# First expert weights split during routing, and the last tile in halves

## The diff under test

- ScalarE makes the high parts of the first four weight chunks one by one within routing, around its two exponentials, and GpSimd, not VectorE, makes their low parts.
- SyncE issues the four loads of block 1's gate and up chunks between the stores of the p rows; they came after all of them, and after the down chunks of block 0.
- TensorE runs the p product of tile 7 between the products of the two tables; it came after both.
- VectorE makes three of the overflow steps before it waits for the table products, and the other four after the slot table; the buffers `eb` and `eb2` have moved.
- For the last tile TensorE makes the left half of the gate product and then the right half, and tanh, gating, sum and store run once for each half.

```diff
@@ -185,15 +185,16 @@
         assert top[0] <= GFFN0, top[0] - GFFN0
         ovf8 = take(NE * 8)
         rel = take(NE)
+        eb2 = take(NOVF * NE)
         assert top[0] <= HB0
         top[0] = HB0
         Ph.append(take(NT * P))
         V[0] = take(NT * 2 * NBLK)
-        eb, eb2 = (mem[:, HB0 + i * NOVF * NE:HB0 + (i + 1) * NOVF * NE] for i in range(2))
         assert top[0] <= HT0
         top[0] = HT0
         oh = take(NT * NBLK)
         cmp16 = take(NOVF)
+        eb = take(NOVF * NE)
         assert top[0] <= TAIL
         top[0] = TAIL
         iota = take(P)
@@ -672,6 +673,10 @@
             for c in range(4):
                 sp.wait_ge(s_wlv, lo_count(J_OUT + c))
                 sp.dma_start(raw_view(c), expert_chunk(0, c)).then_inc(s_mraw[c], 16)
+            def load_expert_chunk(e, c, lo_before):
+                sp.wait_ge(s_mlv, lo_before)
+                sp.dma_start(raw_view(c), expert_chunk(e, c)).then_inc(s_mraw[c], 16)
+
             for n in range(2 * NT + 2, 3 * NT):
                 load_x(n)
                 t = n - 2 * NT - 2
@@ -684,19 +689,18 @@
                 if t + 2 < NT:
                     load_p(t + 2)
                 r = rows_of(t)
+                if t == NT - 3:
+                    load_expert_chunk(1, 1, job(0, 1) + 1)
                 sp.wait_ge(s_convs, 1 + 2 * (t - Q0) + 2)
                 sp.dma_start(Q[t * P:t * P + r], q_out[0:r]).then_inc(s_uos, 16)
+                if t in (Q0 + 1, NT - 3, NT - 2):
+                    c = {Q0 + 1: 0, NT - 3: 2, NT - 2: 3}[t]
+                    load_expert_chunk(1, c, job(0, c) + 1)
             sp.wait_ge(s_3p, NQ)
             sp.dma_start(raw_view(4), expert_chunk(0, 4)).then_inc(s_mraw[4], 16)
             sp.wait_ge(s_uos, 16 + 16 * NQ)
             sp.dma_start(raw_view(5), expert_chunk(0, 5)).then_inc(s_mraw[5], 16)
 
-            def load_expert_chunk(e, c, lo_before):
-                sp.wait_ge(s_mlv, lo_before)
-                sp.dma_start(raw_view(c), expert_chunk(e, c)).then_inc(s_mraw[c], 16)
-
-            for c in range(4):
-                load_expert_chunk(1, c, job(0, c) + 1)
             with sp.Fori(1, NE - 1) as e:
                 for c in range(6):
                     load_expert_chunk(e + 1 if c < 4 else e, c, 6 * e + (c + 1))
@@ -756,11 +760,14 @@
                     load_projected(t - 1)
                 if t >= 3:
                     q = t - 3
-                    r = rows_of(q)
-                    sp.wait_ge(s_3f, q + 1)
-                    dst = o["y_prompt"][0, q * P:(q + 1) * P] if q < TS else o["y_sample"][0]
-                    sp.dma_start(dst, fin[q % 2][0:r]).then_inc(s_out[q % 2], 16)
-            sp.wait_ge(s_out[0], 16 * 5)
+                    if q < TS:
+                        sp.wait_ge(s_3f, q + 1)
+                        sp.dma_start(o["y_prompt"][0, q * P:(q + 1) * P], fin[q % 2]).then_inc(s_out[q % 2], 16)
+            for h in range(2):
+                at = slice(h * C, (h + 1) * C)
+                sp.wait_ge(s_3f, NT + h)
+                sp.dma_start(o["y_sample"][0][:, at], fin[TS % 2][0:SAMPLE, at]).then_inc(s_out[TS % 2], 16)
+            sp.wait_ge(s_out[0], 16 * 6)
             sp.wait_ge(s_out[1], 16 * 4)
 
 
@@ -874,6 +881,11 @@
                 pool.wait_ge(s_h, t)
                 rstd(r1, ss1, 1.0 / D, s_hr, t + 1)
 
+            for c in range(4):
+                pool.wait_ge(s_mhi, c + 1)
+                at = slice(c * CH, (c + 1) * CH)
+                lo_part(nc.gpsimd, whl[:, 1, at], whl[:, 0, at], raw[c]).then_inc(s_mlv, 3 if c == 3 else 1)
+
             def col(table, v):
                 return table[:, v:v + 1] if isinstance(v, int) else table[:, bass.ds(v, 1)]
 
@@ -1203,21 +1215,26 @@
                         act.wait_ge(s_hr, t)
                     square_sum(R[:, t, :], junk_of(x1_junk, D), ss1, s_hs)
 
-            act.wait_ge(s_rta, 1)
-            nc.scalar.activation(eqc, dc, ACT.Exp).then_inc(s_rta, 1)
-            p_turned(2)
-            projected(0)
-            act.wait_ge(s_rta, 3)
-            nc.scalar.activation(e2, mt, ACT.Exp).then_inc(s_rta, 1)
-            p_turned(3)
-            projected(1)
-
-
             def expert_hi(J, slot, c, arrived, used, jobs=1):
                 act.wait_ge(s_mraw[c], arrived)
                 if used is not None:
                     act.wait_ge(s_use, used)
                 nc.scalar.activation(whl[:, 0, slot * CH:(slot + 1) * CH], raw[c], ACT.Copy).then_inc(s_mhi, jobs)
+
+            act.wait_ge(s_w, NT)
+            expert_hi(0, 0, 0, 16, None)
+            act.wait_ge(s_rta, 1)
+            nc.scalar.activation(eqc, dc, ACT.Exp).then_inc(s_rta, 1)
+            expert_hi(1, 1, 1, 16, None)
+            p_turned(2)
+            projected(0)
+            act.wait_ge(s_rta, 3)
+            nc.scalar.activation(e2, mt, ACT.Exp).then_inc(s_rta, 1)
+            expert_hi(2, 2, 2, 16, None)
+            p_turned(3)
+            projected(1)
+            expert_hi(3, 3, 3, 16, None, 3)
+
 
             def slots_hi(b, count):
                 act.wait_ge(s_xst, count)
@@ -1242,15 +1259,11 @@
                     act.wait_ge(s_idx, indexed)
                 nc.scalar.activation(y[:, 0:C], bank(5), ACT.Copy, scale=w_cur[b]).then_inc(s_y0, 1)
 
-            act.wait_ge(s_w, NT)
-            for c in range(4):
-                expert_hi(c, c, c, 16, None, 3 if c == 3 else 1)
-                if c < 2:
-                    p_turned(c + 4)
-                if c < 3:
-                    projected(c + 2)
+            for i in range(2, NQ):
+                if i + 2 < NQ:
+                    p_turned(i + 2)
+                projected(i)
             slots_hi(0, 1)
-            projected(NQ - 1)
             slots_hi(1, 2)
             gate_tanh(2, None)
             act.wait_ge(s_idx0, 4)
@@ -1328,9 +1341,10 @@
                     x2_hi(t + 1)
                 if t + 3 < NT:
                     x2_square(t + 3)
-            act.wait_ge(s_3g, NT)
             act.wait_ge(s_3f, NT - 2)
-            nc.scalar.activation(tg[(NT - 1) % 2], banks2(2 + 2 * ((NT - 1) % 2)), ACT.Tanh, scale=0.5).then_inc(s_3th, 1)
+            for h in range(2):
+                act.wait_ge(s_3g, NT + h)
+                nc.scalar.activation(tg[TS % 2][:, h * C:(h + 1) * C], bank(2 + 2 * (TS % 2) + h), ACT.Tanh, scale=0.5).then_inc(s_3th, 1)
 
 
         @block.vector
@@ -1754,6 +1768,15 @@
                 chain(tt(Vv[:, :, 0, :], r3(oh, NBLK), over(idk[k], NBLK), ALU.mult))
                 nc.vector.tensor_tensor(Vv[:, :, 1, :], r3(oh, NBLK), over(wk[k], NBLK), ALU.mult).then_inc(s_rt, 1)
 
+            def expert_lo(J, slot, c, jobs=1):
+                dve.wait_ge(s_mhi, J + 1)
+                at = slice(slot * CH, (slot + 1) * CH)
+                lo_part(nc.vector, whl[:, 1, at], whl[:, 0, at], raw[c]).then_inc(s_mlv, jobs)
+
+            j16 = over(iota[:, 0:NOVF], NE)
+            chain(tt(r3(eb, NE), rowof(start, NOVF), j16, ALU.is_le))
+            chain(tt(r3(eb2, NE), rowof(end, NOVF), j16, ALU.is_gt))
+            chain(tt(eb, eb, eb2, ALU.mult))
             dve.wait_ge(s_rtp, 3)
             ids, wts = bank(2, 2 * NBLK)[:, 0:NBLK], bank(2, 2 * NBLK)[:, NBLK:2 * NBLK]
             chain(nc.vector.tensor_scalar(tmp48, ids, 0.0, 4096.0, ALU.is_equal, ALU.mult))
@@ -1766,21 +1789,6 @@
             chain(nc.vector.tensor_copy(idx_scatter.bitcast(I32), tmp48))
             nc.vector.tensor_copy(wtab, wts).then_inc(s_tab, 1)
 
-            j16 = over(iota[:, 0:NOVF], NE)
-            chain(tt(r3(eb, NE), rowof(start, NOVF), j16, ALU.is_le))
-            chain(tt(r3(eb2, NE), rowof(end, NOVF), j16, ALU.is_gt))
-            chain(tt(eb, eb, eb2, ALU.mult))
-            chain(tt(r3(eb, NE), r3(eb, NE), rowof(iota[:, 0:NE], NOVF), ALU.mult))
-            chain(red(cmp16, r3(eb, NE), AX.X, ALU.add))
-            chain(nc.vector.tensor_copy(ebk.bitcast(I32), cmp16))
-            nc.vector.tensor_copy(novf.bitcast(I32), end[:, NE - 1:NE]).then_inc(s_tab, 1)
-
-
-            def expert_lo(J, slot, c, jobs=1):
-                dve.wait_ge(s_mhi, J + 1)
-                at = slice(slot * CH, (slot + 1) * CH)
-                lo_part(nc.vector, whl[:, 1, at], whl[:, 0, at], raw[c]).then_inc(s_mlv, jobs)
-
             def slots_lo(b, count):
                 dve.wait_ge(s_xsh, count)
                 lo_part(nc.vector, ahl[:, b, 1, :], ahl[:, b, 0, :], banks2(0)).then_inc(s_xsl, 1)
@@ -1804,14 +1812,16 @@
                 dve.wait_ge(s_idx, indexed)
                 nc.vector.tensor_scalar(y[:, C:2 * C], bank(6), w_cur[b], None, ALU.mult).then_inc(s_y1, 1)
 
-            expert_lo(0, 0, 0)
+            chain(tt(r3(eb, NE), r3(eb, NE), rowof(iota[:, 0:NE], NOVF), ALU.mult))
+            chain(red(cmp16, r3(eb, NE), AX.X, ALU.add))
+            chain(nc.vector.tensor_copy(ebk.bitcast(I32), cmp16))
+            nc.vector.tensor_copy(novf.bitcast(I32), end[:, NE - 1:NE]).then_inc(s_tab, 1)
+
             slots_lo(0, 1)
```

(22 more changed lines are left out.)

## The computation

```python
def moe_ffn(h, idx, wts, w_g, w_u, w_d):        # two experts of 32 for each token, blocks of 128 slots
    ...
    def expert_block(args):
        xb, e = args
        return (jax.nn.silu(xb @ w_g[e]) * (xb @ w_u[e])) @ w_d[e]
    ys = lax.map(expert_block, (xs, block_e)).reshape(S, D)
    out = jnp.zeros((N + 1, D), h.dtype).at[slot_tok].add(ys * slot_w[:, None].astype(ys.dtype))
    return out[:N]
...
    h = rms_norm(x, lp['g_ffn']).reshape(B * T, D)
    idx, wts = hier_route(h, lp['w_coarse'], lp['b_coarse'], lp['w_fine'], lp['b_fine'])
    x = x + moe_ffn(h, idx, wts, lp['w_e_gate'], lp['w_e_up'], lp['w_e_down']).reshape(B, T, D)
    gate = jax.nn.sigmoid(rms_norm(x, lp['g_ple']) @ lp['w_ple_gate'])
    return x + gate * (p @ lp['w_ple_proj'])
```

## The kernel as it stood

| What | Value |
|---|---|
| time, median of 3 | 1289.12 us (1288.11 to 1291.49) |
| profiled execution: time / span | 1287.65 us / 1285.9 us |
| TensorE, VectorE, ScalarE, GpSimd busy | 95%, 75%, 56%, 32% |
| TensorE from 577 to 1140 us | 563.00 us busy of 563.00 us |
| TensorE from 564 to 569 us | 0.41 us busy of 5.00 us |
| first gather issued by GpSimd | 541.76 us |
| first block's rows transposed | 546.69 us |
| last matmul of the kernel ends | about 1278.9 us |

### One profiled run, no edit

How to read it: one execution, slowest core, us unless ns; L and a number is a source line. 1 busy time by engine, 2 the same in 40 slices (tenths; PEclk the granted TensorE clock), 3 DMA queues, 4 the chain that set the end, 5 groups by cost and what they waited for, 6 DMA issues and landing times.

```text
span 1285.9 us, 18156 instructions
## 1 busy us (share of the span) xinstructions
PE 1218.7 (95%) x6291; PEld 1015.9 (79%) x6291; DVE 958.7 (75%) x966; ACT 716.3 (56%) x881; POOL 411.0 (32%) x397
## 2 busy tenths in 40 slices
PE   6999988899999999779999999999999999996997
PEld 5887977788788888468888888888888888865886
DVE  5223957788783324879999999999999999975652
ACT  4223325655571221447788777787777777763221
POOL 1000016665141000124554445544455444530000
PEclk9999998999999999989999999999999999998999
DMA  7831001000243220289999999999999999955421
GB/s 257 170 65 37 1 17 61 31 28 1 96 174 130 82 74 29 95 331 368 384 369 384 379 370 364 372 391 380 383 398 389 395 411 403 397 215 196 164 99 49
DMA packets 79487, 287.44 MB, mean 224 GB/s; under 512 B 32848, under 2 KB 35600, under 8 KB 54094
## 3 DMA queue, kind: packets, MB, share of 16 engines
q1 hardware_dynamic: 69214, 268.93, 56.3%
q0 software_dynamic: 10224, 17.85, 3.7%
HBM read 275.60 MB, written 30.60 MB: 238 GB/s over the span
## 4 chain that ended last, share of the span: by engine, by line
PE 54%; DVE 3%; DMA 2%; issue 1%; ACT 1%; POOLq 0%; POOL 0%; SPq 0%; DVEq 0%; ACTq 0%
PE ps L462 16%; PE ps L464 16%; PE ps L463 16%; PE ps L1911 4%; DMA mem<-in_w_e_gate 1%; DVE whl L443 1%; PE ps L2196 1%; PE ps L1918 1%; DMA y_rows<-mem 0%; DMA mem<-y_rows 0%; ACT whl L1220 0%; PE ps L2267 0%; DVE mem L1751 0%; DVE mem L1859 0%; DVE mem L1858 0%
## 5 line engine op out<-in xcount | busy, mean ns | idle before, releaser
L443 DVE TENSOR_TENSOR whl<-mem,whl 128x2048 fp32r<-128x2048 f32 (+2 forms) x216 | 489.5, 2268 | 36.2 <-ACT whl L1220 29.7
L462 PE MATMUL ps<-whl,ahl 128*128 128x512 f32 x1136 | 451.3, 397 | 7.3 <-DVE ahl L443 5.7
L1220 ACT ACTIVATE whl<-mem 128x2048 fp32r<-128x2048 f32 x202 | 387.5, 1919 | 100.0 <-PE ps L464 93.8
L464 PE MATMUL ps<-whl,ahl 128*128 128x512 f32 x1136 | 439.7, 387 | 0.0
L463 PE MATMUL ps<-whl,ahl 128*128 128x512 f32 x1136 | 438.9, 386 | 0.0
L462 PEld LDWEIGHTS ps<-whl,ahl 128*128 128x128 f32 x1136 | 216.7, 191 | 49.4 <-DVE whl L443 3.4
L464 PEld LDWEIGHTS ps<-whl,ahl 128*128 128x128 f32 x1136 | 215.7, 190 | 44.0
L463 PEld LDWEIGHTS ps<-whl,ahl 128*128 128x128 f32 x1136 | 216.3, 190 | 39.8
L892 POOL DMA_INDIRECT y_rows<-mem x35 | 93.8, 2681 | 299.0 <-DVE mem L1805 298.2
L777 POOL TENSOR_SCALAR mem<-mem 128x1 f32<-128x1 f32 (+2 forms) x68 | 20.5, 301 | 396.5 <-ACT mem L968 363.8
L968 ACT ACTIVATE mem<-mem 128x1024 bf16<-128x1024 f32 (+1 forms) x54 | 49.1, 909 | 162.1 <-DVE mem L1702 97.2
(11 more groups left out here) (227 smaller groups left out, 1314.9 us busy)
## 6 DMA issues: line engine op xcount, KB each, us to landing
mem<-in_w_e_gate SPq DMA_DIRECT2D x66, 1024.0 KB, 7.6
mem<-in_w_e_up SPq DMA_DIRECT2D x66, 1024.0 KB, 7.6
mem<-in_w_e_down SPq DMA_DIRECT2D x66, 1024.0 KB, 7.9
mem<-in_x_prompt SPq DMA_DIRECT2D x24, 512.0 KB, 3.5
mem<-y_rows SPq DMA_DIRECT2D x16, 512.0 KB, 5.1
mem<-in_w_in SPq DMA_DIRECT2D x4, 1024.0 KB, 11.8
mem<-in_w_out SPq DMA_DIRECT2D x4, 1024.0 KB, 6.4
h_rows<-mem SPq DMA_DIRECT2D x8, 512.0 KB, 2.6
```

The source lines that it names most:

```text
L443: return which.tensor_tensor(out, full, hi.bitcast(F32), ALU.subtract)
L462: nc.tensor.matmul(out, act_hi, whl[:, 0, w_at], start=first, stop=False)
L464: return nc.tensor.matmul(out, act_lo, whl[:, 0, w_at], start=False, stop=last)
L1220: nc.scalar.activation(whl[:, 0, slot * CH:(slot + 1) * CH], raw[c], ACT.Copy).then_inc(s_mhi, jobs)
```

## Measured

Change in run time: +0.63%.

The changed kernel took 1296.82 us (median of 6, 1294.92 to 1302.30), the kernel before 1288.61 us in as many runs. The ratio is 1.0063, with a 95% interval of 1.0042 to 1.0083: slower by 0.4 to 0.8%. The profiled execution of the changed kernel took 1298.87 us with a span of 1297.1 us, 11.2 us more than the span before.

The account below looks back on a forecast made before the run. VectorE's routing chain sets the pace up to the first expert block, then TensorE, never idle from block 1 until the experts end. +2.5 - 3.5 - 1.6 = -2.6 us gives 1286.5 us, range 1282.0 to 1291.0 us (8 in 10).

Parts of the forecast that it names:

- GpSimd's length: In routing: each GpSimd split is eight times a 256-column operation of 0.64 us, so four fill about 20 us.
- What they cost VectorE: In routing: beside GpSimd, VectorE operations with two SBUF inputs take 1.11 us instead of 0.74 us; about +2.5 us.
- the forecast's slow case: Splits and VectorE's chain slow each other 1.5 times in wide operations, last split delaying the gather: 6 us more, 1292.5 us.
- The p product between the tables: In TensorE's 4.25 us wait for the second table, a p product keeps the clock up: about -1.4 us.
- ScalarE's chunk and the p loads: In routing: second weight chunk delays p store and load ahead of count products, +1 us; 1 MB loads, 0 to +1 us.
- The gap ahead of block 1: Ahead of block 1: gap shrinks to about 2.5 us, -2.3 us, and shorter spell at low clock, -1.2 us.
- The last tile in halves: At the end: two VectorE steps of 1.22 us and a tanh run as halves, first ones hidden: -1.6 us.

## Afterwards

### Why the prediction was wrong

The main cause of the measured outcome: GpSimd's four low parts, each one instruction of 4.51 us, ran beside VectorE's routing chain, and each held the next VectorE step with two SBUF inputs until it was done. Four steps of about 0.17 us took 3.23, 4.27, 4.31 and 4.18 us, together 15.3 us more, and the routing chain grew from 23.20 to 38.48 us, by the same 15.3 us. With these low parts left out and all else of the change kept, the kernel took 1285.73 us instead of 1296.82 us; with the splits alone moved in the kernel before, it took 1304.52 us.

The forecast was 1286.5 us, 2.6 us faster than before, with a range of 1282.0 to 1291.0 us. The measured 1296.82 us lies above it. Its steps:

- **GpSimd's length.** Four low parts were put at about 20 us; they took 18.0 us. Right to a tenth.
- **What they cost VectorE: the step that failed.** The forecast read a VectorE operation of 1.11 us beside GpSimd, 0.74 us without, as a rate, half as much again on wide operations, and came to +2.5 us. That is a small slowing of many steps. Measured: four steps held to the end of a GpSimd instruction, +15.3 us. The loss does not go by the width of VectorE's step (the held ones are among the narrowest) but by what is left of GpSimd's instruction. Even the forecast's slow case, 1292.5 us, was built on the same rate. The 0.37 us can as well be a wait for GpSimd's operation; the rows are behind this list.
- **The p product between the tables.** Forecast -1.4 us from a higher clock. The second table's products did run in 2.14 us instead of 3.55 us, but they began 1.8 us after the table was ready, as the p product was still running; the clock fell ahead of the first table's products instead, which took 4.16 us at a granted clock of 0.50, the 1.2 GHz level. From the table's end to the products' end it was 3.9 us, against 3.6 us before. Nothing gained where it was forecast.
- **ScalarE's chunk and the p loads.** Forecast +1 us for the count products and up to +1 us for the loads. Without GpSimd's low parts the routing chain was 0.6 us longer than before, and TensorE's wait for a p load grew from 0.48 to 3.75 us; with that late p row, and the p product now ahead of them, the products there ended 4.9 us after the second table, 1.3 us later than before. The size was about right.
- **The gap ahead of block 1.** Forecast -3.5 us. From block 0's transposes to block 2's it took 26.3 us instead of 30.6 us: -4.3 us. The wait was 2.6 us shorter (2.21 us instead of 4.77 us), and the stretch behind it took 6.05 us at a granted clock of 1.00 instead of 8.67 us at 0.67, another 2.6 us; the stretch ahead of it took 0.9 us more, at 0.81 instead of 0.90. Right in kind, a little small.
- **The last tile in halves.** Forecast -1.6 us, measured -2.2 us (4.8 us instead of 7.0 us after the last matmul). Right in kind, a little small.

The operation of 1.11 us whose time was read as a rate, with the rows around it in the trace of the kernel before:

```profile
284.05 0.69 DVE L1515 SCALAR_TENSOR_TENSOR mem<-mem 128x512 f32<-128x512 f32 x1
```

```profile
284.18 1.05 POOL L802 TENSOR_TENSOR mem<-mem 128x256 f32<-128x256 f32 x1
285.30 1.06 POOL L803 TENSOR_TENSOR mem<-mem 128x256 f32<-128x256 f32 x1
```

It began at 284.66 us and ended at 285.77 us. The ends alternate, about half a microsecond apart: VectorE at 284.74, GpSimd at 285.23, VectorE at 285.77, GpSimd at 286.36 us, and GpSimd's two operations were long as well (0.64 and 0.74 us just before). This looks like taking turns. Between operations this short a turn costs 0.4 us and passes for a rate; beside an instruction of 4.51 us it cost up to 4.1 us. To tell the two apart, one has to see where each instruction ends, not only how long it took.

The sum in the profiled executions: +15.3 us in the chain, +0.4 us to the gather, -4.3 us at block 1, -2.2 us at the end, and +2.3 us between the last block and the last matmul, which makes +11.5 us; the spans differ by 11.2 us, as routing also began 0.2 us earlier. The 2.3 us after the last block are not explained: the stretch from there to the last matmul took 140.9 us in the changed kernel, 138.6 us before and 138.0 us without GpSimd's low parts. The difference lies wholly ahead of the last stage's first transposes (30.9 us against 28.6 us; behind them both took 110.0 us), where the chain of work runs over stores to and loads from `y_rows`. One profiled execution of each cannot say whether the change lengthens it.

The rest of the change was overrated as a whole: with GpSimd's low parts left out it brought 1.7 us by the medians (ratio 0.9984, 0.9966 to 1.0002, so at most 4.4 us), where the other terms of the forecast come to about 5 us (-1.4, +1, 0 to +1, -3.5 and -1.6). In the profiled execution the stretches that the change touches gained 3.6 us: 1.4 us up to block 2 and 2.2 us at the end.

### What to carry to other kernels

Work given to an idle GpSimd is not free when VectorE is on the critical path: it can hold VectorE's next step with two SBUF inputs for the whole of its instruction, however short that step is by itself. When two engines slow each other, compare the end times of their rows before taking the ratio of two durations as a rate. VectorE's reductions and its steps with an input in PSUM were not held here, so stretches made of these, or in which VectorE waits, are the first places to try for long GpSimd operations; no kernel with them placed so was run. Cutting them into pieces turned four long waits into many short ones and gave back only part.

### What the runs showed of the hardware

- One GpSimd instruction reading SBUF and one VectorE instruction with two SBUF inputs took turns by whole instructions: the held step ended 0.02 to 0.04 us after GpSimd's, whether that was a subtraction of 4.51 us or a copy of 1.89 us. The Trainium skill, page "SBUF — State Buffer", section "SBUF: two separate sides", calls the pair of SBUF ports that the two engines share "an exclusive lock, not a bandwidth split"; the traces agree.
- VectorE's reductions, its reciprocal and its tensor_tensor with an input in PSUM were not held (0.17, 0.21 and 0.42 us beside GpSimd). A tensor_scalar on 12 columns with one SBUF input was held: 0.50 us instead of 0.17 us beside GpSimd's pieces of 256 columns. The Trainium skill, page "SBUF — State Buffer", section "Who interferes with whom", names tensor_scalar among the operations that can take the shared pair, and tensor_reduce as one that never contends on this chip; both agree with these rows.
- GpSimd is slower beside VectorE too: in the kernel before, two of its operations on 256 columns took 1.05 and 1.06 us beside VectorE steps of 512 columns with two SBUF inputs, and 0.64 and 0.74 us just before.
- The Trainium skill, page "GPSIMD Engine Reference", section "Elementwise — side-by-side cycle accounting", gives 4497 ns for a tensor_tensor add of 2048 fp32 columns; the traces have 4.50 to 4.51 us for the subtraction.
